# Decay segments of a state-space stage placed in other units of the weight stream

**Profiler page.** One profiled execution on the slowest core, in us unless ns is written; L12 is line 12 of the kernel. 1 busy time (PEld: TensorE's weight loads), 2 busy tenths in 40 slices (PEclk: granted clock), 3 DMA queues, 4 the chain that ended last, 5 costly groups with the idle time before them and its releaser, 6 DMA issues.

```text
span 1911.0 us, 27080 instructions
## 1 busy us (share of the span) xinstructions
PE 1885.2 (99%) x9554; PEld 1598.1 (84%) x9554; DVE 1157.8 (61%) x1291; ACT 941.9 (49%) x1134; POOL 56.2 (3%) x101
## 2 busy tenths in 40 slices
PE   9999999999999999999999999999999999999997
PEld 8888888888888888878888888888888888888885
DVE  7645555656556777765555576556555655665674
ACT  6544444545445666654444464344434443444563
POOL 2000000000000000000000000100000000000010
PEclk9999999999999999999999999999999999999999
DMA  7665555665665745456566566656565565556553
GB/s 251 223 218 181 175 174 176 211 214 196 190 195 168 239 161 172 155 175 193 192 201 197 173 203 217 199 181 197 193 192 186 193 191 195 187 178 201 177 190 124
DMA packets 99949, 364.62 MB, mean 191 GB/s; under 512 B 11544, under 2 KB 11688, under 8 KB 99464
## 3 DMA queue, kind: packets, MB, share of 16 engines
q1 hardware_dynamic: 96624, 351.32, 57.2%
q0 software_dynamic: 2960, 12.36, 1.8%
q10 hardware_dynamic: 304, 0.12, 0.0%
HBM read 361.60 MB, written 3.70 MB: 191 GB/s over the span
## 4 chain that ended last, share of the span: by engine, by line
PE 94%; ACT 2%; DVE 2%; issue 1%; DVEq 0%; ACTq 0%; POOL 0%; POOLq 0%
PE ps L1413 26%; PE ps L1435 18%; PE ps L1437 18%; PE ps L1436 18%; PE ps L1417 13%; ACT w_hi L330 1%; DVE w_lo L712 1%; PE ps L1591 0%; PE ps L1457 0%; ACT decay L494 0%; PE ps L1657 0%; ACT decay L496 0%; DVE rg L1009 0%; DVE xs L909 0%; PE ps L1580 0%
## 5 line engine op out<-in xcount | busy, mean ns | idle before, releaser
L712 DVE TENSOR_TENSOR w_lo<-w_raw,w_hi 128x1024 fp32r<-128x1024 f32 x662 | 808.5, 1228 | 614.5 <-ACT w_hi L330 611.8
L330 ACT ACTIVATE w_hi<-w_raw 128x1024 fp32r<-128x1024 f32 x662 | 693.8, 1057 | 703.5 <-PE ps L1437 487.6
L1413 PE MATMUL ps<-act,w_hi 128*128 128x512 f32 x2320 | 734.0, 397 | 4.3 <-DVE w_lo L712 3.6
L1435 PE MATMUL ps<-w_hi,act 128*128 128x512 f32 x1344 | 525.4, 391 | 1.6 <-DVE act L1142 0.8
L1437 PE MATMUL ps<-w_hi,act 128*128 128x512 f32 x1344 | 523.5, 390 | 0.0
L1436 PE MATMUL ps<-w_lo,act 128*128 128x512 f32 x1344 | 523.4, 389 | 0.0
L1417 PEld LDWEIGHTS ps<-act,w_lo 128*128 128x128 f32 x2320 | 435.8, 188 | 102.0
L1417 PE MATMUL ps<-act,w_lo 128*128 128x256 f32 x2320 | 457.5, 278 | 0.0
L1413 PEld LDWEIGHTS ps<-act,w_hi 128*128 128x128 f32 x2320 | 355.0, 189 | 7.8 <-issue 6.1
L1435 PEld LDWEIGHTS ps<-w_hi,act 128*128 128x128 f32 x1344 | 252.7, 188 | 55.0 <-issue 2.3
L1436 PEld LDWEIGHTS ps<-w_lo,act 128*128 128x128 f32 x1344 | 252.8, 188 | 52.3
(11 more groups left out here) (215 smaller groups left out, 844.0 us busy)
## 6 DMA issues: line engine op xcount, KB each, us to landing
w_raw<-w_stream SPq DMA_DIRECT2D x662, 512.0 KB, 4.2
a_rows<-decay_rows POOLq DMA_DIRECT2D x8, 512.0 KB, 5.3
x_T<-x_in SPq DMA_DIRECT2D x4, 512.0 KB, 8.9
x_tok<-x_tok_in POOLq DMA_DIRECT2D x4, 512.0 KB, 6.4
out<-x_tok SPq DMA_DIRECT2D x3, 512.0 KB, 2.8
bias<-bias_rows POOLq DMA_DIRECT2D x8, 128.0 KB, 3.2
gain_mix<-gains_in POOLq DMA_DIRECT2D x1, 1024.0 KB, 5.5
gain_mlp<-gains_in POOLq DMA_DIRECT2D x1, 1024.0 KB, 7.4
```

The lines of the kernel that those rows point to most:

```text
L330: act.activation(whi[:, s, :], raw[:, s, :], ACT.Copy).then_inc(hi_ready, 1)
L712: dve.tensor_tensor(wlo[:, s, :], raw[:, s, :], whi[:, s, :], ALU.subtract)\
L1413: pe.matmul(bank[2 * g + t], whi[:, s, at_:at_ + P], a.rearrange("p a t -> p (a t)"), start=first and i == 0, stop=False)
L1435: pe.matmul(out_, hi, whi[:, s, n], start=first and i == 0, stop=False)
```

**Old kernel.**

| what | value |
|---|---|
| median of 3 runs | 1911.07 us |
| the profiled execution's own time | 1912.59 us |
| its span in the trace | 1911.0 us |
| TensorE matmul busy | 1885.2 us (99%) |
| VectorE busy | 1157.8 us (61%) |
| ScalarE busy | 941.9 us (49%) |
| TensorE's share of the chain that ended last | 94% |

**Reference program.**

```python
a_cum = jnp.cumsum(a, axis=-1)
causal = jnp.tril(jnp.ones((L, L), dtype=bool))
seg = a_cum[..., :, None] - a_cum[..., None, :]
decay_in = jnp.exp(jnp.where(causal, seg, -jnp.inf))
cb = jnp.einsum("bclgn,bcsgn->bgcls", cm, bm)
y_diag = jnp.einsum("bgcls,bgecls,bcsgep->bclgep", cb, decay_in, xdt)
...
y = y + d_skip[:, None] * xs_h
y = y.reshape(b, s, SSM_D_INNER) * jax.nn.silu(z)
yg = y.reshape(b, s, SSM_GROUPS, SSM_D_INNER // SSM_GROUPS)
yg = yg * lax.rsqrt(jnp.mean(yg * yg, axis=-1, keepdims=True) + NORM_EPS)
```

**Modification.** The two sets of segments of a group's first half, made in units 1 and 2 of the group, are made in units 13 and 14 of the group in front (for the first group, in its own units 1 and 3). Those of the second half, made in units 4 and 5, are made in units 0 and 2. The Exp of the two halves stay in units 4 and 5. The waits for `y_done`, which guard the decay tiles, move with the segments; each half now has its own.

```diff
-            def segments(g, half, two, first):
+            def segments(g, half, two):
 
                 if two == 0:
                     act.wait_ge(a_rows_loaded[half], g * 16 + 16)
-                    if not first:
-                        act.wait_ge(y_done, g * 2)
                 for i in (2 * two, 2 * two + 1):
                     h = 4 * half + i
                     act.activation(decay[half][:, i, 0:T], a_rows[:, h, :], ACT.Relu,
...
                     step(g * 16, U + c)
                     if c == 1 and not first:
                         group_std(g - 1)
-                    if c == 4:
-                        decay_exp(g, 0)
-                    if c in (1, 2, 4, 5):
-                        segments(g, c // 4, (c - 1) % 3, first)
-                    if c == 5:
-                        decay_exp(g, 1)
+                    if first and c in (1, 3):
+                        segments(g, 0, c // 2)
+                    if c in (0, 2):
+                        if c == 0 and not first:
+                            act.wait_ge(y_done, g * 2)
+                        segments(g, 1, c // 2)
+                    if c in (4, 5):
+                        decay_exp(g, c - 4)
+                    if c in (13, 14) and not last:
+                        if c == 13:
+                            act.wait_ge(y_done, g * 2 + 1)
+                        segments(g + 1, 0, c - 13)
                     if c == 3 and not first:
                         group_hi(g - 1)
```

**Effect.** The kernel now needs 0.58% less time.

The changed kernel takes 1900.7 us (median of 4 runs, 1900.55 to 1900.79); the kernel before took 1911.86 us beside it (median of 4, 1911.01 to 1912.69). The ratio is 0.9942, 95% interval 0.9931 to 0.9954.

What follows compares the result with a forecast made beforehand. TensorE was taken to set the end in the state-space stage. 1911.07 us less 8.8 us of waits gave 1902.3 at best; 0.5 us left for small remaining gaps made 1902.8 us, range 1901.6 to 1906.0.

Steps and rivals of the forecast that it cites:

- How the waits go: State-space stage: Silu of xs ends some 4.1 us sooner (2.76 + 1.38), against 3.1 us of TensorE gaps in a group.
- The feared turn: First group, unit 0: second half's rows land late, TensorE stalls over 8.8 us, about 1915 us; slower by over 0.2%: 0.03.
- the waits as the most that can be won: State-space stage, three groups: TensorE's 5.5, 2.5 and 0.8 us of waits, 8.8 us in all, are the most removable.
- gaps that stay: State-space stage: small TensorE gaps remain after the change, allowed 0.5 us above the best case of 1902.3 us.

**Why the prediction was right on the mechanism and wrong on the size.**

- **The cause.** The change makes the kernel faster because the waits of TensorE in three of the four groups of the state-space stage are gone, for the Silu of `xs` and for a split weight, which ScalarE made late behind the segments: 8.86 us of listed waits fell to none there, and the groups got 3.61, 3.58 and 4.75 us shorter, which is the 11.9 us between the two traces. With the old order put back in the second and third group alone the kernel took 1907.69 us, and with it put back in the last group alone 1905.42 us, against 1900.7 us. By the lower set of each kernel's runs that is 7.0 us and 3.2 us, 10.2 of the 10.3 us by which the change wins over the lower set of before.
- **How the waits go: right.** The forecast was that the Silu of `xs` comes about 4.1 us sooner, 2.76 us by emptying units 4 and 5 and 1.38 us through the group norm, with about 1 us to spare. In the second group it came 4.19 us sooner (706.52 to 702.33), and 0.80 us is to spare. Each move alone leaves waits: with only the second half's segments moved, to units 0 and 2, the kernel took 1902.3 us with two waits of about 0.3 us for the Silu, and with only the first half's moved, to the group in front, 1906.93 us with three of 1.5 to 1.8 us.
- **The feared turn: it did not come.** The fear was that rows landing late in the first group would stall TensorE, for a time of about 1915 us. The first group wants the rows of the second half first, in unit 0; in the trace after, its segments start at 631.00 us, right behind the split at 630.04, with no idle time listed between.
- **The step that failed: the waits as the most that can be won.** The prediction held the 8.8 us of listed waits to be the ceiling, so 1902.3 us at best, and left 0.5 us for gaps that stay; its range reached 0.7 us below that floor, with no term for it. No gap stayed, and a gap costs more than its wait. The term was mis-sized: the gaps cost 10.3 us. What it lacked is the restart. Matmul records overlap, 0.39 us long and 0.23 us apart for a pair on `w_lo`, and a wait is counted only from the end of the last record; the first pair after it is slower too. A wait listed with 1.28 us held TensorE up by 1.53 us. Over the three groups the restarts are 0.51, 0.48 and 0.50 us, 1.5 us in all. From 1911.07 us, 8.86 us of waits and 1.49 us of restart lead to 1900.72 us; measured were 1900.7.
- **The pages on this.** The Trainium skill, "TensorE: Matmul & The Clock Gate", section "Step-by-step: what each phase is for", says that the drain of one matmul is hidden under the fill of the next, and that a lone one can't hide it. The trace agrees, with 0.39 us records 0.23 us apart. The Trainium skill, "Trainium Kernel Development and Optimization", section "Performance Expectations", calls matmul busy time a bad metric for how close a kernel is to its roofline, because matmuls are pipelined. The trace agrees in that the busy share did not tell the two kernels apart: it was 99% before and after, and 3.1 us less after for the same matmuls, part of it from the clock.
- **A cost left out: the clock.** In the profiled execution before, the granted clock fell behind the two gaps of the last group (means of 0.85 and 0.86 in two stretches of 6 us, 0.50 from 817 to 819 us), from the level of 2.4 GHz to that of 1.2, which cost 1.59 us: in the kernel with the old order in the last group alone, that group with waits of the same length and a clock of 1.00 took 51.13 us instead of 52.72. The fall comes in some executions only. Of the kernel before 10 of 19 runs lie in the upper set, 1.6 us above the others; with the gaps put back in the last group alone 4 of 6, in the second and third alone 3 of 10, with only the first half's segments moved 1 of 8, and with only the second half's moved none of 4. The changed kernel has none in 4. So the gain is 10.3 us against the lower set of before (1911.03 to 1900.7) and 12.0 against the upper (1912.66). That each of the upper runs had such a fall is seen in the two of them that have a trace, and argued for the rest; two traces from the lower set of a kernel that has both (old order in the last group alone, first half's segments moved alone) have a clock of 1.00 in the whole stage.
- **A page on the clock.** The Trainium skill, "TensorE: Matmul & The Clock Gate", section "What's actually happening", names two states of the clock, 1.2 and 2.4 GHz, and says that no level between them was measured. The traces agree: in the trace before, the granted clock was 0.50 from 817 to 819 us and 1.00 from 820 to 830 us, and the 0.85 and 0.86 are means over both.

**What to carry to other kernels.**

When TensorE sets the end and has a few short waits, find the one run of another engine's back-to-back work behind which they stand, and move work that is ready early out of it to where that engine waits for TensorE anyway. Price a gap by the starts of the matmuls on both sides against the undisturbed step, not by the listed wait: here that was 0.2 to 0.3 us more for each gap. And look at the granted clock right behind the gaps, since gaps of 1 to 2 us can also bring some executions of a kernel a fall of the clock that others don't have.

**What was not expected of the hardware.**

Two waits of 0.80 and 1.86 us, about 5 us apart, were followed by a fall of the granted clock in one execution of the kernel before (1.34 us for eight transposes, 1912.59 us in all). With the old order in the last group alone, waits of 0.81 and 1.86 us were followed by none (1.09 us, 1903.85 us in all). Which executions it hits is open; no run here tells. With only the second half's segments moved, a wait listed with 0.32 us held TensorE up by 0.55 us, and its last group lost 0.24 us with no wait listed at all.
